# A mixture of experts four at a time: quarters of TensorE's columns, rows added on the chip

## The edit

Four experts are computed side by side, 32 rows each (`CAP`), in quarters of the columns. Overflow blocks are now 16, for rows beyond 32, still in twelve phases of four blocks. The four gather buffers all belong to one phase, and are filled again when the phase before is done; until now they were two pairs, filled in turn. Rows are no longer scattered and read back: behind each down phase, `Y` is multiplied by `share`, a matrix of gates at the places of the tokens, and the products gather in four PSUM banks over all twelve down phases (`add_rows`). From the third four on, TensorE multiplies constants (`ident`, `ones_d`), four products of 128 columns, ahead of each of the second to fourth awaited matrix of a kind. The end works from the PSUM banks.

```diff
-CAP = 64
-OVER = 8
-NPAIR = NEXP // 2
+CAP = 32
+OVER = 16
+NQUAD = NEXP // 4
 WBUF = 13
-ONCE = (12, 13, 4)
+ONCE = (12, 13, 11)
 LOAD_ORDER = [i for i in range(WBUF + len(ONCE)) if i != ONCE[2]] + [ONCE[2], *range(WBUF + len(ONCE), 3 * NEXP)]
...
+def phase_before_turn(q):
+    f = 2 * q - 3
     return (f,) + PHASES[f] if 0 <= f < len(PHASES) else (None, None, None)
...
+def phase_after_down(q):
+    f = 2 * q - 2
+    return (f,) + PHASES[f] if q < NQUAD - 1 and 0 <= f < len(PHASES) else (None, None, None)
...
-            def load_overflow(f, q, kind):
+            def load_overflow(f, o, kind):
                 if f == 0:
-                    pool.wait_ge(s_over.sem, s_over.after())
-                if f < 2:
-                    pool.wait_ge(s_w_used.sem, s_w_used.after(CHUNKS[EXPERTS_AT + ONCE[f]]))
+                    for once in ONCE[:2]:
+                        pool.wait_ge(s_w_used.sem, s_w_used.after(CHUNKS[EXPERTS_AT + once]))
                 else:
-                    q_, kind_ = PHASES[f - 2]
-                    pool.wait_ge(s_w_used.sem, s_w_used.after((kind_, 0, OVERS[q_][1]), 0))
-                for half_, e in enumerate(OVERS[q]):
-                    pool.indirect_dma_start(out=wo[2 * (f % 2) + half_][:, :], out_offset=None, in_=expert_rows(kind),
+                    o_, kind_ = PHASES[f - 1]
+                    pool.wait_ge(s_w_used.sem, s_w_used.after((kind_, 0, OVERS[o_][3]), 0))
+                for i, e in enumerate(OVERS[o]):
+                    pool.indirect_dma_start(out=wo[i][:, :], out_offset=None, in_=expert_rows(kind),
                                             in_offset=bass.IndirectOffsetOnAxis(ap=wrow[:, e - NEXP:e - NEXP + 1], axis=0),
-                                            bounds_check=NEXP * P - 1, oob_is_err=False).then_inc(s_small if f % 2 == 0 else s_gather, 16)
-            def return_rows(ab):
-                y = Y_ORDER.index(ab)
-                d = ab[0] // 2
-                pool.wait_ge(s_y_left.sem, s_y_left.after(y))
-                pool.wait_ge(s_y_right.sem, s_y_right.after(y))
-                pool.indirect_dma_start(out=spread[0:SLOTS, :], out_offset=bass.IndirectOffsetOnAxis(ap=dest[:, d:d + 1], axis=0),
-                                        in_=Yb[:, y % 2, :], in_offset=None, bounds_check=SLOTS - 1,
-                                        oob_is_err=False).then_inc(s_scat[y % 2], 16)
-            pool.wait_ge(s_dest.sem, s_dest.after(0))
-            pool.wait_ge(s_w_used.sem, s_w_used.after(CHUNKS[EXPERTS_AT + ONCE[2]]))
-            fill(Yb[:, 1, :], 0.0)
-            pool.indirect_dma_start(out=spread[0:SLOTS, :], out_offset=bass.IndirectOffsetOnAxis(ap=dest[:, NPAIR - 1:NPAIR], axis=0),
-                                    in_=Yb[:, 1, :], in_offset=None, bounds_check=SLOTS - 1,
-                                    oob_is_err=False).then_inc(s_scat[1], 16)
-            for p in range(NPAIR):
-                if p >= 1:
-                    return_rows(PAIRS[p - 1])
-                f, q, kind = phase_at(p)
-                if phase_at(p + 2)[0] is not None:
-                    load_overflow(*phase_at(p + 2))
-                if p == NPAIR - 1:
-                    pool.wait_ge(s_w_used.sem, s_w_used.after(("gb", 0, OVERS[-1][1]), 0))
+                                            bounds_check=NEXP * P - 1, oob_is_err=False).then_inc(s_gather, 16)
+            pool.wait_ge(s_over.sem, s_over.after())
+            fill(wo[0][:, :], 0.0)
+            fill(wo[2][:, :], 0.0)
+            for f, (o, kind) in enumerate(PHASES):
+                load_overflow(f, o, kind)
...
+            def y_left(four):
+                y = Y_ORDER.index(four)
+                act.wait_ge(s_down.sem, s_down.after(y))
                 if y:
-                    act.wait_ge(s_scat[y % 2], 16 * (y // 2 + y % 2))
-                act.activation(Yb[:, y % 2, 0:512], ps[4 + 2 * (y % 2)][:, :], ACT.Copy).then_inc(s_y_left.sem, s_y_left.event(y))
+                    act.wait_ge(s_summed_y.sem, s_summed_y.after(y - 1))
+                act.activation(Y[:, 0:512], ps[DOWN_BANK][:, :], ACT.Copy).then_inc(s_y_left.sem, s_y_left.event(y))
...
+            def shares(y):
+                four = Y_ORDER[y]
+                slot = slot_of[:, four[0] // 4:four[0] // 4 + 1] if four[0] < NEXP else slot_of_o[:, (four[0] - NEXP) // 4:(four[0] - NEXP) // 4 + 1]
+                if y >= 2:
+                    dve.wait_ge(s_summed_y.sem, s_summed_y.after(y - 2))
+                g = share[y % 2]
+                dve.scalar_tensor_tensor(g[:, :], row_at[:, :], slot, row_gate[:, :], ALU.is_equal, ALU.mult).then_inc(s_share.sem, s_share.event("both", y))
+                dve.wait_ge(s_share.sem, s_share.after("both", y))
+                dve.tensor_tensor(g[:, 0:T2], g[:, 0:T2], g[:, T2:2 * T2], ALU.add).then_inc(s_share.sem, s_share.event(y))
...
-                    for half_, e in enumerate(ab):
-                        mm = pe.matmul(ps[bank][CAP * half_:CAP * half_ + CAP, cs], x[:, half_, j, :],
-                                       weights[half_][:, 256 * j:256 * j + 256], start=(j == 0), stop=(j == 7))
+                    for i, e in enumerate(four):
+                        mm = pe.matmul(ps[bank][CAP * i:CAP * i + CAP, cs], x[:, i, j, :],
+                                       weights[i][:, 256 * j:256 * j + 256], start=(j == 0), stop=(j == 7))
                         if j == 7:
                             mm.then_inc(s_w_used.sem, s_w_used.event(((kind, 0, e), 0)))
...
+            def quarters_narrow(y, h_, weights, four):
+                if y:
+                    pe.wait_ge(s_y_left.sem, s_y_left.after(y - 1))
                 for h in range(2):
+                    if h and y:
+                        pe.wait_ge(s_y_right.sem, s_y_right.after(y - 1))
                     for j in range(2):
-                        for half_, e in enumerate(ab):
-                            rows = slice(CAP * half_, CAP * half_ + CAP)
-                            mm = pe.matmul(ps[4 + 2 * (y % 2) + h][rows, :], h_[:, j, rows],
-                                           weights[half_][:, 1024 * j + 512 * h:1024 * j + 512 * h + 512],
+                        for i, e in enumerate(four):
+                            rows = slice(CAP * i, CAP * i + CAP)
+                            mm = pe.matmul(ps[DOWN_BANK + h][rows, :], h_[:, j, rows],
+                                           weights[i][:, 1024 * j + 512 * h:1024 * j + 512 * h + 512],
                                            start=(j == 0), stop=(j == 1))
-                            if h == 0 and j == 1 and half_ == 1 and ab == PAIRS[-1]:
-                                mm.then_inc(s_resid.sem, s_resid.event("half"))
                             if h == 1 and j == 1:
                                 mm.then_inc(s_w_used.sem, s_w_used.event((("dn", 0, e), 0)))
-            def landed_weights(kind, p):
-                ns = [CHUNK_NO[((kind, 0, e), 0)] for e in PAIRS[p]]
-                for n in ns:
+                    if h == 0:
+                        mm.then_inc(s_down.sem, s_down.event(y))
...
+                ns = [CHUNK_NO[((kind, 0, e), 0)] for e in QUADS[q]]
+                for i, n in enumerate(ns):
+                    if i and q >= 2:
+                        for _ in range(4):
+                            pe.matmul(ps[0][:, 256:384], ident[:, :], ones_d[:, :], start=True, stop=True)
                     expert_landed(pe, n)
                 return [ebuf[EXPERT_BUFFER[n - EXPERTS_AT]] for n in ns]
...
+            def phase(f, o_, kind):
                 if kind == "ga":
+                    pe.wait_ge(s_slot_a.sem, s_slot_a.after("over", o_))
+                    pe.wait_ge(s_slot_b.sem, s_slot_b.after("over", o_))
+                    if o_ >= 1:
+                        pe.wait_ge(s_hut_copied.sem, s_hut_copied.after("over", o_ - 1))
+                pe.wait_ge(s_gather, 64 * (f + 1))
+                weights = [w[:, :] for w in wo]
+                if kind == "dn":
+                    pe.wait_ge(s_hut_copied.sem, s_hut_copied.after("over", o_))
+                    quarters_narrow(Y_ORDER.index(OVERS[o_]), hut_o[:, :, :], weights, OVERS[o_])
                 else:
+                    quarters_wide(kind, 1, xso[:, :, :, :], weights, OVERS[o_])
...
+            def add_rows(y):
+                pe.wait_ge(s_share.sem, s_share.after(y))
+                pe.wait_ge(s_y_left.sem, s_y_left.after(y))
+                pe.wait_ge(s_y_right.sem, s_y_right.after(y))
+                last = y == len(Y_ORDER) - 1
+                for t in range(2):
+                    for h in range(2):
+                        o = pe.matmul(ps[ACC_BANK[t][h]][:, :], share[y % 2][:, P * t:P * t + P], Y[:, 512 * h:512 * h + 512],
+                                      start=(y == 0), stop=last, skip_group_check=True)
+                        if last:
+                            o.then_inc(s_resid.sem, s_resid.event("last", t, h))
```

(219 more changed lines are left out.)

426 lines of the change are left out of this document (129 added, 297 removed).

## What the kernel has to compute

```python
def hierarchical_moe(h, w_rg, b_rg, w_re, b_re, w_gate, w_up, w_down):
    ...
    weights = (g_w * e_w).astype(h.dtype)
    expert = (g_idx * EXPERTS_PER_GROUP + e_idx).reshape(-1)
    order = jnp.argsort(expert)
    inv = jnp.argsort(order)
    xs = tok[order // TOP_K]
    sizes = jnp.bincount(expert, length=N_EXPERTS).astype(jnp.int32)
    hg = lax.ragged_dot(xs, w_gate, sizes)
    hu = lax.ragged_dot(xs, w_up, sizes)
    ys = lax.ragged_dot(jax.nn.silu(hg) * hu, w_down, sizes)
    ys = ys[inv].reshape(N, TOP_K, D)
    out = jnp.einsum('nkd,nk->nd', ys, weights)
...
    x = x + ga2 * rmsnorm(y, ln2_post[l])
```

## Where the time went without the edit

| | before |
|---|---|
| time, median of three runs | 1091.73 us (1091.68 to 1092.75) |
| span of the profiled execution | 1089.5 us |
| TensorE busy, share of the span | 97% |
| VectorE busy | 63% |
| ScalarE busy | 48% |
| DMA, bytes over the span | 253.76 MB |

### Profiler output for the unedited kernel

The page is one execution under the profiler, slowest core; times in us unless marked ns, Lnnn a source line. Parts: engine busy times, 40 slices in busy tenths (PEclk is TensorE's granted clock), DMA queues, the critical chain, the costliest instruction groups (busy, mean ns, idle before and its releaser), DMA issues.

```text
span 1089.5 us, 20788 instructions
## 1 busy us (share of the span) xinstructions
PE 1060.6 (97%) x8464; PEld 917.4 (84%) x8464; DVE 688.6 (63%) x1304; ACT 521.7 (48%) x915; POOL 101.5 (9%) x169
## 2 busy tenths in 40 slices
PE   8999999999999999999999999999999999999994
PEld 6888999999999888889999999998899755555552
DVE  5685788888855667598888975778555621111114
ACT  4544666656544545485666554575463211111113
POOL 5010000000000000010000003000100022221210
PEclk9999999999999999999999999999998999999998
DMA  9664575777645455467687555744249699999994
GB/s 275 218 222 161 158 232 157 210 219 228 200 161 183 155 184 183 137 195 209 185 243 213 178 174 175 211 155 117 78 157 421 253 413 417 414 416 415 414 409 172
DMA packets 201919, 253.76 MB, mean 233 GB/s; under 512 B 21968, under 2 KB 181265, under 8 KB 189537
## 3 DMA queue, kind: packets, MB, share of 16 engines
q1 hardware_dynamic: 187406, 223.65, 60.5%
q0 software_dynamic: 14000, 28.63, 7.7%
q10 hardware_dynamic: 419, 0.16, 0.1%
HBM read 274.39 MB, written 11.55 MB: 262 GB/s over the span
## 4 chain that ended last, share of the span: by engine, by line
PE 84%; DVE 6%; ACT 4%; issue 2%; SPq 2%; DMA 2%; DVEq 0%; ACTq 0%; POOLq 0%
PE ps L925 18%; PE ps L926 17%; PE ps L927 17%; PE ps L3100 13%; PE ps L3113 6%; DVE wlo L879 1%; PE ps L818 1%; ACT whi L859 1%; PE ps L2664 1%; SPq L1071 1%; PE ps L3088 1%; DMA yl<-spread 1%; ACT xhi L884 1%; PE ps L3143 1%; PE ps L3045 1%
## 5 line engine op out<-in xcount | busy, mean ns | idle before, releaser
L925 PE MATMUL ps<-xhi,whi 128*128 128x272 f32 (+2 forms) x1312 | 386.1, 294 | 7.4 <-DVE xlo L894 3.0
L926 PE MATMUL ps<-xlo,whi 128*128 128x272 f32 (+2 forms) x1312 | 375.2, 286 | 0.0
L927 PE MATMUL ps<-xhi,wlo 128*128 128x272 f32 (+2 forms) x1312 | 374.1, 285 | 0.0
L879 DVE TENSOR_TENSOR wlo<-raw,whi 128x2048 fp32r<-128x2048 f32 (+1 forms) x112 | 252.1, 2253 | 96.1 <-ACT whi L859 95.8
L859 ACT ACTIVATE whi<-raw 128x2048 fp32r<-128x2048 f32 (+1 forms) x112 | 210.8, 1883 | 174.9 <-PE ps L927 174.5
L925 PEld LDWEIGHTS ps<-xhi,whi 128*128 128x128 f32 x1312 | 247.1, 188 | 16.4 <-issue 12.4
L926 PEld LDWEIGHTS ps<-xlo,whi 128*128 128x128 f32 x1312 | 247.1, 188 | 1.1 <-issue 0.5
L927 PEld LDWEIGHTS ps<-xhi,wlo 128*128 128x128 f32 x1312 | 246.9, 188 | 0.0
L925 PE MATMUL ps<-hhi,whi 128*128 128x272 f32 (+2 forms) x384 | 110.5, 288 | 0.0
L926 PE MATMUL ps<-hlo,whi 128*128 128x272 f32 (+2 forms) x384 | 109.3, 285 | 0.0
L927 PE MATMUL ps<-hhi,wlo 128*128 128x272 f32 (+2 forms) x384 | 109.0, 284 | 0.0
(11 more groups left out here) (527 smaller groups left out, 1772.4 us busy)
## 6 DMA issues: line engine op xcount, KB each, us to landing
raw<-in_w_up SPq DMA_DIRECT2D x88, 512.0 KB, 5.2
raw<-in_w_in SPq DMA_DIRECT2D x32, 1024.0 KB, 5.5
ada<-in_w_ada POOLq DMA_DIRECT2D x48, 512.0 KB, 5.2
raw<-in_w_down SPq DMA_DIRECT2D x16, 896.0 KB, 4.6
raw<-in_w_exp_gate SPq DMA_DIRECT2D x10, 1024.0 KB, 12.8
raw<-in_w_exp_up SPq DMA_DIRECT2D x10, 1024.0 KB, 16.2
raw<-in_w_exp_down SPq DMA_DIRECT2D x10, 1024.0 KB, 12.3
raw<-in_w_out SPq DMA_DIRECT2D x8, 1024.0 KB, 4.9
```

The costliest lines, as they stand in the source:

```text
L879: dve.tensor_tensor(wlo[SLOT[n]][:, 0:nk, :], raw[n % RAW][:, 0:nk, :], whi[SLOT[n]][:, 0:nk, :].bitcast(F32), ALU.subtract).then_inc(s_w_ ...
L925: pe.matmul(dst, ah, bh, start=first, stop=False, **kw)
L926: pe.matmul(dst, ah, bl, start=False, stop=False, **kw)
L927: return pe.matmul(dst, al, bh, start=False, stop=last, **kw)
```

## Expected

TensorE and the DMA engines were both taken to be at their limit in the expert stage. From 1091.7 us, 6 us for a later last down phase and minus 13 us at the end gave about 1084 us, range 1069 to 1101.

## On the chip

Change in run time: +4.2%.

| | before | after |
|---|---|---|
| time, median | 1092.24 us (1091.68 to 1093.38, four runs) | 1137.84 us (1134.33 to 1142.14, four runs) |
| ratio of the runs | | 1.0424, 95% interval 1.0394 to 1.0454 |
| span of the profiled execution | 1089.5 us | 1138.2 us |
| first expert product begins | 850.70 us | 850.38 us |
| last down phase ends | 1064.2 us | 1126.5 us |

The change makes the kernel 4.2% slower. The tail got shorter by 13.6 us; the expert stage grew from 213.5 to 276.1 us.

What follows compares the result with a forecast made beforehand.

Steps and rivals of the forecast that it cites:

- The tail: After the last down phase: copy, sums, squares, scaling and store take 12 us in place of 25.3, 13 less.
- The cost of the single set: Expert stage: four gather buffers refilled only after the preceding phase add 2 to 4 us in most quads, for 1097 us.
- 8.2 us to landing: Overflow gathers: time until they land, set behind four issues, taken from the kernel before.
- the 7 us of work: Between two overflow phases: some 7 us of work, held against the issues and landing of the gathers.
- TensorE's own work: Expert stage: quads two to seven cost TensorE 29 to 33 us each; last down phase ends near 1070 us.
- Overflow loads: Overflow gathers: an expert with over 32 rows would load 3.1 MB more, 7.6 us.
- The halved products: Expert products: 32 products, four side by side, take 3.45 us, where 40, two side by side, take 8.63 us.
- the loads are the floor: Expert stage: with the constants wholly hidden, it would end with its loads, at 1073 us.

## Review

### Why the prediction was wrong

The forecast was 1084 us, a gain of 8 us, in a range of 1069 to 1101 us; the measured time is 1137.84 us, slower by 4.2%. The main cause is the overflow phases' single set of four gather buffers: a phase's weights are gathered only after the phase before has been multiplied, so each phase starts a round of issues and landing that the next must wait out. With a second set of buffers and all its work done, though with four buffers fewer for the plain loads, the changed kernel took 1108.58 us, 29.3 us less; with only the first of the twelve phases gathering, the others' weights left out, 1109.1 us. The rest of the loss is TensorE's products of constants: with a second set and without them the kernel took 1092.48 us, as before the change.

**The cost of the single set: right mechanism, wrong size.** This is the step that failed. The prediction named the single set as the strongest way to slower, but put it at 2 to 4 us in most quads (a quad is four experts side by side) and at 1097 us in all, outside its forecast. Its 8.2 us to landing came from the kernel before, from gathers that moved nothing, and the term was short even by that row: GpSimd issued the gathers there 1.3 us apart, so four of them land some 12 us after the first issue, 5 us more than the 7 us of work. In the change the landings of the early rounds took 14.88 and 14.18 us, behind some 4.7 us of issues: nearly 20 us between the end of one phase and the start of the next. Against that stand 7 to 11 us of TensorE's work from the first phase of a quad to the second, and 16.4 us from the second to the first of the next quad. TensorE waited ahead of five of the eleven later phases, 24.8 us in all.

The waits were also counted as additions to a sum of work, while a round takes as long as the longer of the two, TensorE's work or the gathers. With the constants the 16.4 us of work cover a round of gathers in all but the first of six such gaps; without them some 5.6 us of that work are gone, and TensorE waits in five of the six. So with the constants alone left out the kernel took 1136.69 us, within its spread no less than with them, and TensorE's waits for gathers rose from 28.2 us in six waits to 64.2 us in eleven. In both kernels the eleven rounds came to a mean of 20.0 us.

**TensorE's own work: counted too short.** The last down phase was to end near 1070 us. With the gathers of the first phase alone it ended at 1097.0 us. Two terms come to about these 27 us. TensorE was idle for 13.1 us between 850 and 920 us, for which the sum had no term: the row sum of the first four waits 6.8 us for its gates, because VectorE first lists the overflow blocks (859.8 to 868.8 us in the changed kernel), and the first phase's gathers land only at 892 us. And from the third four on a quad took 33.4 us, where 29 to 33 us was counted; over six quads that is some 14 us, an estimate from the middle of that range. The constants were to be hidden only where a landing is awaited, which is right, but in this kernel no landing of a plain load was awaited, so they were plain work: without them as well, the kernel took 1082.97 us, 26.1 us less, bound by loads at 419 to 421 GB/s.

**Overflow loads.** 3.1 MB, 7.6 us, were reckoned for each expert with over 32 rows. One expert has that many: GpSimd's queue moved 3.70 MB, of which 0.5 MB are a gain. With a second set, without constants and with all weights gathered, the kernel took 1092.48 us, the same as before (ratio 1.0013, 0.9999 to 1.0026); some 5 us of that, an estimate at its 411 GB/s, would be the 2.1 MB that the second and third phase gather.

**What held.** The halved products: gate and up of four experts take 7.17 us together, 3.59 us each, where 3.45 was forecast. The tail: 11.7 us after the last down phase, where 12 was forecast and 25.3 us stood before. That the loads are the floor held in kind, not in size: the kernel without constants and without the later gathers was bound by its loads and took 1082.97 us, 10 us above the 1073 us that was named for constants wholly hidden.

What stays open is whether the change can win at all with every weight gathered: the one that came nearest, with a second set and without constants, had 9 buffers used in turn for the loads in place of 13 and ended level with the kernel before, and the two losses in it, gathered bytes and fewer buffers, weren't separated.

### What to carry to other kernels

When a buffer loses its twin, lay out one round of the loop it closes (last use, issues, landing, next use) and hold it against the work in each of the gaps between two uses, the shortest first; where the round is longer, work that is saved turns into waiting, and work that is added there is free. Take the landing time from transfers as many and as large as those of the new kernel, and count one issue for each. Filler work meant for waits is free only where the waits are: check first that the thing waited for isn't already there.

### What the runs showed of the hardware

An indirect gather whose rows are all skipped is not free. Nine of twelve phases gather nothing, yet each gather costs GpSimd 0.99 us, and the last of a phase's four took from 4.8 to 12.2 us from issue to landing in the stretches below. The packets of GpSimd's queue (packets, MB, share) in the changed kernel and with the first phase's gathers alone show that an empty gather still passes through the DMA engines:

```profile
q0 software_dynamic: 7056, 3.70, 4.5%
```

```profile
q0 software_dynamic: 720, 1.57, 1.6%
```

The first is 48 gathers and a gain, the second four gathers and a gain: 144 packets for each transfer, whether it moves a megabyte or nothing.

How long the landing takes goes, by and large, with the other traffic. The windows view over stretches from the issue of a phase's last gather to its landing, in the changed kernel, and in a second block one of the kernel without constants:

```profile
902.23:917.10 14.87, 11.59 (x128) 7.03 (x120) 0.42 (x1) 0.38 (x1) 0.99 (x1) 1.00 1.02 414
...
969.62:981.80 12.18, 2.64 (x28) 0.54 (x19) 1.77 (x3) 0.60 (x1) 0.99 (x1) 0.81 1.00 395
1013.50:1019.70 6.20, 5.65 (x51) 2.83 (x49) 0.40 (x1) 0.60 (x1) 0.99 (x1) 1.00 0.63 240
1083.57:1090.46 6.89, 2.65 (x28) 0.54 (x20) 1.78 (x3) 0.60 (x1) 1.59 (x2) 0.95 1.01 371
```

```profile
1012.30:1017.10 4.80, 2.98 (x28) 0.65 (x20) 1.64 (x3) 0.60 (x1) 0.99 (x1) 1.00 0.62 185
```

The first length is the landing time: 14.87 us at 414 GB/s (with 1 MB of its phase's own), 12.18 us at 395 GB/s, 6.89 us at 371 GB/s and 6.20 us at 240 GB/s with nothing to move, and 4.80 us at 185 GB/s. The other empty rounds of the kernel without constants landed in 8.1 to 8.2 us at 352 to 354 GB/s and in 9.1 to 11.0 us at 393 to 410 GB/s. The Trainium skill, in the section "Queues, rings and completion order" of the page "DMA: Bandwidth & Descriptors", has each DMA engine go round-robin between the queues that it has work for, a packet at a time. By that rule a gather shares each engine with the loads in flight, and the trace agrees in direction: the fuller the engines, the later the landing, though 6.89 us at 371 GB/s lies below 8.1 us at 352 GB/s, and why is not shown.

The constants kept TensorE's clock up, in part. In the changed kernel the granted clock was a mean of 0.91 of 2.4 GHz from 920 to 960 us and of 0.87 from 960 to 1000 us; without the constants it was 0.83 in both, after repeated idle waits, so part of these stretches ran at 1.2 GHz. With the first phase's gathers alone it was 1.00 from 920 to 1040 us with the constants and 0.96 without. It bought nothing here: neither kernel was faster with the constants (1137.84 against 1136.69 us, 1109.1 against 1082.97 us).
